# A hybrid decoder layer with product-key expert gathers: two more buffer rows from gather 9, low weight parts first, w_out in two loads

## Chip, cores and metric

One Trainium2 chip, 8 cores. Each core computes 128 of the 1024 tokens, in two pieces of 64. The metric is the device time in microseconds (us) of the slowest core.

## Reference

```python
D_MODEL, SEQ, DEPTH = 1024, 1024, 1      # float32
PEER_HEADS, N_KEYS, PEER_TOPK = 8, 128, 16

x = x + hybrid_mixer(rmsnorm(x, norm1_g), w_in, ...)
#   z = h @ w_in; differential attention (4 heads, causal), a gated conv module and a short
#   gated conv; x + concat(attention, conv, short conv) @ w_out
x = x + peer(rmsnorm(x, norm2_g), wq, keys, u_tab, v_tab)

def peer_chunk(xc):                      # for each token and each of 8 heads
    q = (xc @ wq).reshape(PEER_CHUNK, PEER_HEADS, 2, PEER_QDIM // 2)
    sub = jnp.einsum("thcd,hcnd->thcn", q, keys)
    s_top, i_top = lax.top_k(sub, PEER_TOPK)
    cand = s_top[:, :, 0, :, None] + s_top[:, :, 1, None, :]
    sel_s, sel_i = lax.top_k(cand.reshape(..., 256), PEER_TOPK)
    eid = i1 * N_KEYS + i2               # the two lists' indices at sel_i
    g = jax.nn.softmax(sel_s, axis=-1)
    act = jax.nn.gelu(jnp.einsum("thkd,td->thk", u_tab[eid], xc), approximate=False)
    return jnp.einsum("thk,thkd->td", g * act, v_tab[eid])
```

## The kernel before

A prologue (PROLOGUE) projects keys and values of the 8 token tiles with TensorE, each float32 product as three (high x high, high x low, low x high part), does the attention and convolutions of the first piece, multiplies by w_out, and chooses the first experts. Then come 128 slots, one for each gather: an indirect DMA of GpSimd fetches 128 rows of 8 KB (u and v of one expert for each token and head), VectorE takes the dot product with u (L1493), ScalarE makes the gate and the diagonal matrix, and TensorE adds the gated v to the sum (L930). Between these, AT_SLOT places the rest: late value tiles, the second piece's attention, and the further choices of experts. The buffers of the gathered rows (1 MB each) lie on the place of the key and value weights: four over the key weights, four over the value weights, which join the ring at gather 14. A row is loaded once the last product that reads its weights is done, and again once its sum is done. w_out (4 MB) is one load, issued when the convolutions' output is ready and all token tiles are squared.

Of the kernel before, what the change touches and what calls it, by code (L numbers as in the profile page):

```python
# [13 lines left out]
P = 128  # L14
# [50 lines left out]


# [3 lines left out]
OPEN = 14  # L70
# [10 lines left out]
def row_places():  # L81
    place, before, loads, count, last = [], [], [], {}, {}
    for g in range(PIECES * SLOTS):
        free = KEY_ROWS + VALUE_ROWS * (g >= OPEN)
        b = min(free, key=lambda i: (last.get(i, -1), i))
        place.append(b)
        before.append(last.get(b))
        last[b] = g
        count[b] = count.get(b, 0) + 1
        loads.append(count[b])  # L90
    return place, before, loads
# [4 lines left out]
AT_ONCE = len(KEY_ROWS)  # L96

# [136 lines left out]
PROLOGUE = [('warm', 0), ('split_part', 0), ('split_w', 0, 0), ('split_w', 0, 1), ('split_part', 1), ('split_w', 0, 2), ('split_w', 0, 3), ('split_x', 1), ('split_w', 0, 4), ('split_w', 0, 5), ('split_w', 0, 6), ('split_w', 0, 7), ('key', 0, 0), ('key', 0, 1), ('warm', 1), ('key', 0, 2), ('key', 0, 3), ('key', 1, 0), ('key', 0, 4), ('key', 1, 1), ('key', 0, 5), ('key', 1, 2), ('key', 0, 6), ('key', 1, 3), ('key', 0, 7), ('key', 1, 4), ('key', 1, 5), ('own_square',), ('split_w', 1, 0), ('split_w', 1, 1), ('split_w', 1, 2), ('split_w', 1, 3), ('key', 1, 6), ('key', 1, 7), ('own',), ('split_w', 1, 4), ('own_root',), ('split_w', 1, 5), ('value', 0, 0), ('value', 1, 0), ('value', 0, 1), ('value', 1, 1), ('value', 0, 2), ('value', 0, 3), ('split_w', 1, 6), ('value', 1, 2), ('split_w', 1, 7), ('value', 0, 4), ('value', 1, 3), ('token_rms', 0), ('key_sums', 0), ('conv_in', 0), ('value', 1, 4), ('value', 0, 5), ('key_norm', 0), ('value', 1, 5), ('value', 0, 6), ('key_sums', 1), ('turn_k', 0), ('value', 0, 7), ('value_out', 0), ('key_norm', 1), ('value', 1, 6), ('turn_k', 1), ('split_x', 2), ('value', 1, 7), ('conv_in', 1), ('conv_in', 2), ('value', 2, 0), ('value_out', 1), ('glu',), ('key', 2, 0), ('taps', 0), ('key', 2, 1), ('taps', 1), ('split_x', 3), ('conv_in', 3), ('taps', 2), ('taps', 3), ('q',), ('token_rms', 1), ('token_rms', 2), ('key', 3, 0), ('conv_in', 4), ('key', 3, 1), ('key', 2, 2), ('value', 2, 1), ('constants',), ('q_norm',), ('key', 3, 2), ('key', 3, 3), ('key', 2, 3), ('short',), ('key', 2, 4), ('split_x', 4), ('key', 2, 5), ('key', 3, 4), ('key', 2, 6), ('value', 2, 2), ('key', 3, 5), ('key', 2, 7), ('key', 3, 6), ('key_sums', 2), ('turn_q',), ('value', 2, 3), ('ln_mean',), ('key', 3, 7), ('value', 2, 4), ('key_norm', 2), ('value', 2, 5), ('value', 2, 6), ('value', 2, 7), ('key_sums', 3), ('value_out', 2), ('ln_var',), ('turn_k', 2), ('value', 3, 0), ('value', 3, 1), ('key', 4, 0), ('value', 3, 2), ('key_norm', 3), ('value', 3, 3), ('value', 3, 4), ('turn_k', 3), ('key', 4, 1), ('key', 4, 2), ('value', 3, 5), ('key', 4, 3), ('value', 3, 6), ('scores', 0, 0), ('token_rms', 3), ('max', 0, 0), ('scores', 0, 1), ('split_x', 5), ('value', 3, 7), ('key', 4, 4), ('key', 4, 5), ('exp', 0, 0), ('max', 0, 1), ('fold', 0, 0), ('value_out', 3), ('turn_probs', 0, 0), ('key', 4, 6), ('key', 4, 7), ('copy_probs', 0, 0), ('outputs', 0, 0), ('exp', 0, 1), ('scores', 0, 2), ('fold', 0, 1), ('turn_probs', 0, 1), ('head_out', 0, 0), ('head_mean', 0, 0), ('key_sums', 4), ('key', 5, 0), ('copy_probs', 0, 1), ('scores', 0, 3), ('outputs', 0, 1), ('key', 5, 1), ('max', 0, 2), ('key', 5, 2), ('head_out', 0, 1), ('exp', 0, 2), ('key', 5, 3), ('fold', 0, 2), ('max', 0, 3), ('turn_probs', 0, 2), ('exp', 0, 3), ('head_mean', 0, 1), ('w_out', 0, 0), ('fold', 0, 3), ('key', 5, 4), ('copy_probs', 0, 2), ('outputs', 0, 2), ('head_out', 0, 2), ('add_head', 0, 0), ('w_out', 0, 1), ('head_mean', 0, 2), ('turn_probs', 0, 3), ('add_head', 0, 1), ('w_out_conv', 0, 0), ('split_x', 6), ('w_out', 0, 2), ('add_head', 0, 2), ('w_out_conv', 0, 1), ('copy_probs', 0, 3), ('outputs', 0, 3), ('key_norm', 4), ('head_out', 0, 3), ('w_out_conv', 0, 2), ('w_out_conv', 0, 3), ('head_mean', 0, 3), ('key', 5, 5), ('w_out_conv', 1, 0), ('add_conv', 0), ('w_out_conv', 1, 1), ('w_out', 0, 3), ('key', 5, 6), ('add_head', 0, 3), ('add_x', 0), ('w_out_conv', 1, 2), ('w_out_conv', 1, 3), ('turn_h2', 0), ('key', 5, 7), ('split_x', 7), ('copy_h2', 0), ('query', 0, 0, 0), ('add_conv', 1), ('query', 0, 0, 1), ('turn_k', 4), ('query', 0, 0, 2), ('key_sums', 5), ('query', 0, 0, 3), ('rms_sum', 0), ('key', 6, 0), ('norm2', 0), ('copy_query', 0, 0), ('turn_query', 0, 0), ('copy_turned', 0, 0), ('key', 7, 0), ('match', 0, 0), ('key', 6, 1), ('copy_match', 0, 0), ('key', 7, 1), ('choose', 0, 0, 0), ('key', 6, 2), ('key', 7, 2), ('choose', 0, 0, 1), ('key', 6, 3), ('key', 7, 3), ('key', 6, 4), ('choose', 0, 0, 2), ('choose', 0, 0, 3), ('key', 7, 4), ('choose', 0, 0, 5), ('key', 6, 5), ('key', 7, 5), ('key', 6, 6), ('key', 7, 6), ('key', 6, 7), ('key', 7, 7), ('key_norm', 5), ('choose', 0, 0, 4), ('key_sums', 6), ('spread', 0), ('h2', 0), ('choose', 0, 0, 6), ('turn_k', 5)]  # L234
# [93 lines left out]


def build(nc, a, table, out):  # L330
    mem = Memory(nc, DMA_SCRATCH + 128, nc.sbuf_usable_end)

    at = mem.at
    w_kv, w_lo = mem.parts("w_kv", [P, 2, KT, DA])
    w_hi = mem.sb("w_hi", [P, 2, KT, DA], F32R)
    over = Memory(nc, at, mem.at)
    places = [over.sb(f"rows{i}", [P, 2 * D]) for i in range(8)]
    rows = places[0:5:4] + places[1:6:4] + places[2:4] + places[6:8]  # L340
# [78 lines left out]
    pick = mem.sb("pick", [P, 2, TOPK, TOPK], BF16)  # L419
    best, best_at = mem.sb("best", [P, 2, TOPK]), mem.sb("best_at", [P, 2, TOPK], U32)  # L420
    best_id = mem.sb("best_id", [P, 2, TOPK], BF16)
    sel, sel_at = mem.sb("sel", [P, TOPK]), mem.sb("sel_at", [P, TOPK], U32)
    sel_ab, rank_ab = mem.sb("sel_ab", [P, 2, TOPK], U32), mem.sb("rank_ab", [P, 2, TOPK])
    chosen = mem.sb("chosen", [P, 2, TOPK])
    gate_sum = mem.sb("gate_sum", [P, 1])
    expert = mem.sb("expert", [P, PIECES * SLOTS], U32)
    gate, act_in = mem.sb("gate", [P, PIECES * SLOTS]), mem.sb("act_in", [P, SLOTS])
    act_out = mem.sb("act_out", [P, SLOTS])
    diag = [mem.sb(f"diag{i}", [P, T]) for i in range(DIAGS)]
    ident, ident_dup = mem.sb("ident", [P, P]), mem.sb("ident_dup", [P, P])  # L430
    ident_b, iota16 = mem.sb("ident_b", [P, P], BF16), mem.sb("iota16", [P, TOPK], BF16)
# [11 lines left out]
    with ExitStack() as ctx:  # L443
# [26 lines left out]
        def empty(*job):  # L470
# [1092 lines left out]
```

## Time and profile before

| | us |
|---|---|
| median of 3 runs | 577.55 (576.57 to 585.01) |
| the profiled execution | 578.77 |
| its span, slowest core (the eight: 569.3 to 577.0) | 577.0 |
| busy: TensorE, VectorE, ScalarE, GpSimd | 441.0, 316.8, 229.2, 162.4 |
| first gather issued | 145.15 |
| last gathered row landed | 569.99 |
| share of the chain that ended last: DMA, PE, DVE | 45%, 34%, 11% |

The span is that of the profiled execution on the slowest core. An engine's busy time is a sum over the whole span. The prologue and the slots have different limits, so stretches are read apart. The granted clock of TensorE is a share of full speed.

### The profile page before, as it was taken

Reading aid. Unit: us, or ns where it says so; the run is one execution under the profiler, and the core shown is the slowest. Engines: PE = TensorE matmul, PEld = TensorE weight load, DVE = VectorE, ACT = ScalarE, POOL = GpSimd, SP = SyncE. Lnnn points to the kernel's source line nnn. Section 1 sums busy time; section 2 is a strip of 40 time slices with the busy share of each in tenths; the row PEclk is TensorE's granted clock in tenths of the full one; section 3 lists DMA queues with packets and bytes.
Section 4 is the critical chain, followed back from the end, with each engine's and each line's share of the span. In section 5 each row is a group of like instructions: output and inputs, shape, how many; then the busy total and the mean of one; then the engine's idle time right before and its main releaser. Section 6 shows DMA issues by size and latency. Waiting matters only on the chain.

```text
span 577.0 us, 5911 instructions; the slowest of 8 cores (569.3 to 577.0 us)
## 1 busy us (share of the span) xinstructions
PE 441.0 (76%) x1870; PEld 211.2 (37%) x1870; DVE 316.8 (55%) x780; ACT 229.2 (40%) x595; POOL 162.4 (28%) x175
## 2 busy tenths in 40 slices
PE   6999999899999785979557657457565745665685
PEld 5789687646655342535113113001210301001011
DVE  2756973234834756555683764763664375443433
ACT  3853447203434365573443343342224324222222
POOL 3020120101453252224434324223233333233210
PEclk8999999889999888699868857755955775555579
DMA  7999685513799999999999999999999999999994
GB/s 218 321 321 291 196 267 174 173 56 147 261 306 300 342 308 339 335 335 336 333 338 335 333 328 332 327 344 325 335 332 326 336 327 336 335 332 336 332 331 175
DMA packets 25551, 170.94 MB, mean 296 GB/s; under 512 B 3248, under 2 KB 3504, under 8 KB 7600
## 3 DMA queue, kind: packets, MB, share of 16 engines
q0 software_dynamic: 18432, 134.23, 69.4%
q1 hardware_dynamic: 6944, 36.21, 19.2%
q10 hardware_dynamic: 144, 0.13, 0.3%
q8 instruction: 15, 0.25, 0.2%
q14 instruction: 16, 0.13, 0.1%
HBM read 170.03 MB, written 0.52 MB: 296 GB/s over the span
## 4 chain that ended last, share of the span: by engine, by line
DMA 45%; PE 34%; DVE 11%; ACT 5%; issue 4%; POOL 0%; SPq 0%; POOLq 0%; DVEq 0%; ACTq 0%
DMA rows<-in_table,expert 41%; PE out_ps L930 7%; PE out_ps L799 6%; PE wide_ps L799 6%; DVE rows L1493 5%; PE turn_ps L766 4%; DMA w_out<-in_w_out 3%; PE turn_ps L855 2%; PE turn_ps L897 2%; DMA w_kv<-in_w_kv 1%; PE wide_ps L829 1%; PE wide_ps L774 1%; PE turn_ps L838 1%; ACT act_out L1138 1%; DVE best_at L1431 1%
## 5 line engine op out<-in xcount | busy, mean ns | idle before, releaser
L930 PE MATMUL out_ps<-rows,diag 128*64 128x512 f32 x512 | 193.8, 856 | 120.9 <-ACT diag L1141 115.3
L1493 DVE CUSTOM_DVE_ANT_0 rows<-rows,h 128x1024 f32<-128x1024 f32 x128 | 156.0, 1224 | 145.2 <-DMA rows<-in_table,expert 142.5
L703 POOL DMA_INDIRECT rows<-in_table,expert x128 | 132.5, 1035 | 262.9 <-PE out_ps L930 237.4
L930 PEld LDWEIGHTS out_ps<-rows,diag 128*64 128x64 f32 x512 | 34.0, 172 | 247.1 <-ACT diag L1141 224.2
L1136 ACT ACTIVATE act_out<-act_in 128x1 f32<-128x1 f32 x119 | 24.0, 202 | 205.4 <-DVE act_in L1493 205.3
L1141 ACT ACTIVATE diag<-ident_dup,act_out 128x64 f32<-128x64 f32 x119 | 41.4, 348 | 3.9
L1138 ACT ACTIVATE act_out<-act_out,gate 128x1 f32<-128x1 f32 x119 | 35.0, 294 | 3.9
L708 POOL TENSOR_TENSOR group_r<-group_r,minus_half 128x8 f32<-128x8 f32 x9 | 15.7, 1750 | 52.5 <-DVE group_r L1270 52.4
L766 PE MATMUL turn_ps<-own,w_conv 128*128 128x188 f32 (+2 forms) x160 | 21.6, 294 | 0.0
L766 PEld LDWEIGHTS turn_ps<-own,w_conv 128*128 128x128 f32 x160 | 21.5, 190 | 0.3
L799 PE MATMUL out_ps<-w_hi,x_hi 128*128 128x512 f32 x40 | 16.9, 422 | 4.3 <-DVE w_kv_lo L1376 4.2
L897 PE MATMUL turn_ps<-wq_pair,h2T 128*64 128x256 f32 x128 | 17.8, 428 | 0.1
L799 PE MATMUL out_ps<-w_hi,x_t_lo 128*128 128x512 f32 x40 | 16.1, 403 | 0.0
L799 PE MATMUL out_ps<-w_kv_lo,x_hi 128*128 128x512 f32 x40 | 16.1, 402 | 0.0
L1230 DVE SCALAR_TENSOR_TENSOR conv<-glu,conv_columns,conv 128x128 f32<-128x128 f32 x60 | 15.9, 342 | 0.0
L829 PEld LDWEIGHTS wide_ps<-fold,prob 128*128 128x128 f32 x96 | 13.9, 226 | 4.7 <-issue 2.8
L1136 ACT ACT_TABLE_LOAD x12 | 15.4, 1283 | 0.2
L708 POOL TENSOR_TENSOR head_r<-head_r,minus_half 128x1 f32<-128x1 f32 x8 | 4.6, 579 | 36.7 <-DVE head_r L1330 36.6
L829 PE MATMUL wide_ps<-fold,prob 128*128 128x64 f32 x96 | 14.8, 313 | 0.3 <-DVE fold L1324 0.3
L799 PE MATMUL out_ps<-w_hi,x_ahead_hi 128*128 128x512 f32 x32 | 14.5, 452 | 0.0
L838 PEld LDWEIGHTS turn_ps<-probT,values 128*128 128x128 f32 x96 | 12.5, 203 | 4.6 <-issue 3.0
L819 PE MATMUL wide_ps<-kT,q_diag 128*128 128x512 f32 x24 | 14.1, 704 | 0.0
(211 smaller groups left out, 627.8 us busy)
## 6 DMA issues: line engine op xcount, KB each, us to landing
w_conv<-in_w_conv SPq DMA_DIRECT2D x5, 1024.0 KB, 19.5
x_tok<-in_x_tok SPq DMA_DIRECT2D x8, 512.0 KB, 10.6
wq_pair<-in_wq SPq DMA_DIRECT2D x2, 2048.0 KB, 13.5
w_out<-in_w_out SPq DMA_DIRECT2D x1, 4096.0 KB, 17.5
w_kv<-in_w_kv SPq DMA_DIRECT2D x7, 512.0 KB, 14.1
x_t<-in_x_t SPq DMA_DIRECT2D x4, 512.0 KB, 5.8
w_q<-in_w_q SPq DMA_DIRECT2D x1, 2048.0 KB, 25.3
x_ahead<-in_x_t SPq DMA_DIRECT2D x4, 512.0 KB, 6.4
```

The costliest lines, as they stand in the source:

```text
L703: pool.indirect_dma_start(rows[b][:], None, table, bass.IndirectOffsetOnAxis(ap=expert[:, g:g + 1], axis=0)).then_inc(gathered[b], 16)
L708: return pool.tensor_tensor(of if to is None else to, of, minus_half[:].broadcast_to(of.shape), ALU.pow)
L766: last = pe.matmul(place("conv_in", j)[:, i * COLS + first:(i + 1) * COLS], w_conv[CONV_PLACE[j]][:, k, i * P:(i + 1) * P], own[:, k, firs ...
L799: last = pe.matmul(place(kind, n)[:, 0:DA], x_part[:, k], w_part[:, c, k], start=(k == 0 and i == 0), stop=(k == KT - 1 and i == 2))
L829: last = pe.matmul(place("turn_probs", s, h)[:, b * T:(b + 1) * T], prob[:, b * P:(b + 1) * P], fold[h % 2][:], start=True, stop=True)
L838: last = pe.matmul(place("outputs", s, h)[:, 0:T], values[:, b, h * DV:(h + 1) * DV], probT[:, h % 2, b], start=(b == 0), stop=(b == block ...
L897: last = pe.matmul(place(*job)[par * T:(par + 1) * T, 0:2 * P], h2T[s][:, k % (HALF // P), k // (HALF // P)], wq_places[p][:, k, par * 2 * ...
L930: last = pe.matmul(sum_place(g // SLOTS, half), diag[g % DIAGS][:], rows[ROW_PLACE[g]][:, D + half * HALF:D + (half + 1) * HALF], start=Fa ...
L1136: then(act.activation(at, act_in[:, g % SLOTS:g % SLOTS + 1], ACT.Gelu))
L1138: then(act.activation(at, at, ACT.Copy, scale=gate[:, g:g + 1]))
L1141: act.activation(into, ident_dup[:, 0:T], ACT.Copy, scale=at).then_inc(diag_ready, 1)
L1493: dve.tensor_tensor_reduce(out=row[:, 0:D], in0=row[:, 0:D], in1=h2[g // SLOTS][:], scale=1.0, scalar=0.0, op0=ALU.mult, op1=ALU.add, accu ...
```

## The change

- The last key tiles (6 and 7) and the last value tiles (7 and the repeated 4) take all products with the low weight parts in their first two steps, and the high parts after that. The places of the rows are renumbered, so that rows 0 and 1 lie over the low key parts and rows 4 and 5 over the low value parts; each row waits for the step that is the last to read its place. Rows 4 and 5 join the ring at gather 9, rows 6 and 7 at gather 14.
- w_out comes in two loads of 2 MB, the part for the heads first, issued after six of the eight token tiles are squared, and the part for the convolutions after all eight.
- The first expert number is written as soon as the first indices are known: the largest sum is that of the two largest. Gather 0 waits for it alone.
- The last gather is two indirect loads, its u half and then its v half, with a semaphore each; the dot product waits for the first, the sum for the second. The filling matmuls behind the sum before the last one are left out.
- The first half of the output is stored from ScalarE's queue, the second from SyncE's.
- PROLOGUE and AT_SLOT, the lists of steps, have the same kinds of step in another order (the lists aren't shown): among others, key tile 5 is taken up before tile 4's last step, w_out for the first three heads comes ahead of the rest of tile 5, `spread` and `h2` of the first piece stand right behind its first match, value tile 4 starts at slot 6 (before: 9) and value tile 7 ends at slot 6 (before: 8).

```diff
+LOW_BLOCKS = [[0, 1, 2, 3], [4, 5, 6, 7]] + [[]] * 6
+HIGH_BLOCKS = [[], [], [0, 1], [2, 3], [4], [5], [6], [7]]
...
-OPEN = 14
+OPEN = (9, 14)
...
-        free = KEY_ROWS + VALUE_ROWS * (g >= OPEN)
+        free = KEY_ROWS + VALUE_ROWS[:2] * (g >= OPEN[0]) + VALUE_ROWS[2:] * (g >= OPEN[1])
...
-    rows = places[0:5:4] + places[1:6:4] + places[2:4] + places[6:8]
+    rows = places[0:2] + places[4:6] + places[2:4] + places[6:8]
...
             sp.wait_ge(conv_out_ready, 2)
+            sp.wait_ge(tok_squared, TT - 2)
+            sp.dma_start(w_out[:, 0:HEADS], a["w_out"][:, 0:HEADS]).then_inc(w_out_heads_loaded, 16)
             sp.wait_ge(tok_squared, TT)
-            sp.dma_start(w_out[:], a["w_out"]).then_inc(w_out_loaded, 16)
+            sp.dma_start(w_out[:, HEADS:], a["w_out"][:, HEADS:]).then_inc(w_out_conv_loaded, 16)
...
-                for i in range(2):
-                    half = slice(i * HALF, (i + 1) * HALF)
-                    sp.wait_ge(out_kept[i], s + 1)
-                    sp.dma_start(out[s * T:(s + 1) * T, half], out_sb[i * T:(i + 1) * T, :]).then_inc(stored, 16)
+                sp.wait_ge(out_kept[1], s + 1)
+                sp.dma_start(out[s * T:(s + 1) * T, HALF:], out_sb[T:P]).then_inc(stored, 16)
...
+            def row(b, g):
+                pool.indirect_dma_start(rows[b][:], None, table,
+                                        bass.IndirectOffsetOnAxis(ap=expert[:, g:g + 1], axis=0)).then_inc(gathered[b], 16)
+
+            def half_row(b, half, signal):
+                pool.indirect_dma_start(rows[b][:, half * D:(half + 1) * D], None, table.rearrange("e (h d) -> (e h) d", h=2),
+                                        bass.IndirectOffsetOnAxis(ap=last_halves[:, half:half + 1], axis=0)).then_inc(signal, 16)
+
             def gather(g):
-                if g == 0:
-                    pool.wait_ge(expert_ready, 1)
+                if g < 2:
+                    pool.wait_ge(expert_ready, g + 1)
                 elif g == TOPK // 2:
-                    pool.wait_ge(expert_ready, 2)
+                    pool.wait_ge(expert_ready, 3)
                 elif g % TOPK == 0:
-                    pool.wait_ge(expert_ready, g // TOPK + 2)
+                    pool.wait_ge(expert_ready, g // TOPK + 3)
                 b, before = ROW_PLACE[g], ROW_BEFORE[g]
                 if before is not None:
                     pool.wait_ge(summed, before + 1)
-                elif b in KEY_ROWS[:2]:
-                    pool.wait_ge(keys_halved, 1)
+                elif b in KEY_ROWS[:3]:
+                    pool.wait_ge(key_weights_passed, b + 1)
                 elif b in KEY_ROWS:
                     pool.wait_ge(*full("key", LATE[2]))
+                elif b in VALUE_ROWS[:3]:
+                    pool.wait_ge(value_weights_passed, b - VALUE_ROWS[0] + 1)
                 else:
                     pool.wait_ge(*full("value", LATE_VALUES[-1]))
-                pool.indirect_dma_start(rows[b][:], None, table,
-                                        bass.IndirectOffsetOnAxis(ap=expert[:, g:g + 1], axis=0)).then_inc(gathered[b], 16)
+                if g == LAST:
+                    pool.wait_ge(halves_ready, 1)
+                    half_row(b, 0, last_u_gathered)
+                    half_row(b, 1, last_v_gathered)
+                else:
+                    row(b, g)
...
-                for i, (x_part, w_part) in enumerate(((upper, w_hi), (upper, w_lo), (lower, w_hi))):
-                    last = pe.matmul(place(kind, n)[:, 0:DA], x_part[:, k], w_part[:, c, k],
-                                     start=(k == 0 and i == 0), stop=(k == KT - 1 and i == 2))
-                if (kind, n, k) == ("key", LATE[2], KT // 2 - 1):
-                    last.then_inc(keys_halved, 1)
+                if (kind == "key" and n in LATE[1:]) or (kind == "value" and n in LATE_VALUES[2:]):
+                    products = [(upper, w_lo, j) for j in LOW_BLOCKS[k]] + [(x_part, w_hi, j) for j in HIGH_BLOCKS[k] for x_part in (upper, lower)]
+                else:
+                    products = [(upper, w_hi, k), (upper, w_lo, k), (lower, w_hi, k)]
+                for i, (x_part, w_part, j) in enumerate(products):
+                    last = pe.matmul(place(kind, n)[:, 0:DA], x_part[:, j], w_part[:, c, j],
+                                     start=(k == 0 and i == 0), stop=(k == KT - 1 and i == len(products) - 1))
+                if kind == "key" and n == LATE[2] and k in (0, 1, 3):
+                    last.then_inc(key_weights_passed, 1)
+                if kind == "value" and n == LATE_VALUES[-1] and k in (0, 1, 3):
+                    last.then_inc(value_weights_passed, 1)
...
             def project_head(s, h):
-                pe.wait_ge(w_out_loaded, 16)
+                pe.wait_ge(w_out_heads_loaded, 16)
                 project_out(("w_out", s, h), mixed_a[:, h], h)
 
             def project_conv(s, i):
                 if i == 0:
-                    pe.wait_ge(w_out_loaded, 16)
+                    pe.wait_ge(w_out_conv_loaded, 16)
...
             def expert_sum(g):
                 pe.wait_ge(diag_ready, g + 1)
+                if g == LAST:
+                    pe.wait_ge(last_v_gathered, 16)
                 for half in range(2):
                     last = pe.matmul(sum_place(g // SLOTS, half), diag[g % DIAGS][:],
                                      rows[ROW_PLACE[g]][:, D + half * HALF:D + (half + 1) * HALF], start=False, stop=(g % SLOTS == SLOTS - 1))
                 last.then_inc(summed, 1)
-                if PIECES * SLOTS - AT_END <= g < PIECES * SLOTS - 1:
+                if PIECES * SLOTS - AT_END <= g < PIECES * SLOTS - 2:
...
+                act.wait_ge(out_kept[0], s + 1)
+                act.dma_start(out[s * T:(s + 1) * T, 0:HALF], out_sb[0:T]).then_inc(stored, 16)
...
+            def expert_of(i, some):
+                dve.scalar_tensor_tensor(expert[:, i * TOPK + some.start:i * TOPK + some.stop], chosen[:, 0, some], float(N_KEYS), chosen[:, 1, some],
+                                         ALU.mult, ALU.add).then_inc(expert_ready, 1)
...
                 if part == 1 and halves:
                     some = lists[0]
+                    dve.tensor_copy(chosen[:, :, 0:1], best_at[:, :, 0:1])
                     then(dve.tensor_copy(best_id[:, :, some], best_at[:, :, some]))
+                    expert_of(i, slice(0, 1))
                     then(dve.tensor_tensor(cand8[:].rearrange("p (a b) -> p a b", a=8), best[:, 0, some].unsqueeze(2).broadcast_to([P, 8, 8]),
                                            best[:, 1, some].unsqueeze(1).broadcast_to([P, 8, 8]), ALU.add))
                     select(0, cand8)
-                    pick_experts(i, some, 3)
+                    pick_experts(i, some, 3, known=1)
...
+                    if i == PIECES * PAIRS - 1:
+                        dve.wait_ge(expert_ready, i + 3)
+                        then(dve.tensor_scalar(last_halves[:, 0:1], expert[:, LAST:LAST + 1], 1, None, ALU.logical_shift_left))
+                        dve.tensor_scalar(last_halves[:, 1:2], last_halves[:, 0:1], 1, None, ALU.bitwise_or).then_inc(halves_ready, 1)
...
-                dve.wait_ge(gathered[ROW_PLACE[g]], 16 * ROW_LOADS[g])
+                if g == LAST:
+                    dve.wait_ge(last_u_gathered, 16)
+                else:
+                    dve.wait_ge(gathered[ROW_PLACE[g]], 16 * ROW_LOADS[g])
```

## Rows read from the trace of the kernel before

**Rows 1.** Busy time by stretch, core 4: us, engines, clock, DMA share, GB/s

```profile
104.00:110.00 6.00, 4.34 (x31) 3.49 (x30) 1.71 (x6) 2.15 (x7) 1.44 (x2) 1.00 0.88 279
...
110.00:125.00 15.00, 14.79 (x63) 8.15 (x59) 4.33 (x6) 2.18 (x6) 0.55 (x1) 0.66 0.12 37
...
160.00:170.00 10.00, 10.00 (x46) 5.11 (x47) 3.07 (x5) 3.11 (x10) 5.14 (x4) 1.00 0.94 283
...
230.00:560.00 330.00, 220.69 (x784) 65.17 (x784) 180.66 (x428) 122.27 (x374) 106.99 (x106) 0.67 0.99 333
```

**Rows 2.** Timeline of the first choice of experts: start us, us, engine, operation

```profile
141.23 0.29 DVE L1431 FIND_INDEX8 best_at<-best,sub 128x8 uint32<-128x128 f32 x1
...
144.15 0.17 DVE L1417 SCALAR_TENSOR_TENSOR expert<-chosen 128x8 uint32<-128x8 f32 x1
```

**Rows 3.** The chain of waits that ended last: start us, us, what

```profile
92.00 17.46 DMA w_out<-in_w_out
...
571.97 1.10 PE out_ps L930 x4
```

More of the change, by code:

```diff
@@ L96 @@
 AT_ONCE = len(KEY_ROWS)
+LAST = PIECES * SLOTS - 1
 def gathers_after():
@@ new lines @@
+PROLOGUE = [('warm', 0), ('split_part', 0), ('split_w', 0, 0), ('split_w', 0, 1), ('split_part', 1), ('split_w', 0, 2), ('split_w', 0, 3), ('split_x', 1), ('split_w', 0, 4), ('split_w', 0, 5), ('split_w', 0, 6), ('split_w', 0, 7), ('key', 0, 0), ('key', 0, 1), ('warm', 1), ('key', 0, 2), ('key', 0, 3), ('key', 1, 0), ('key', 0, 4), ('key', 1, 1), ('key', 0, 5), ('key', 1, 2), ('key', 0, 6), ('key', 1, 3), ('key', 0, 7), ('key', 1, 4), ('key', 1, 5), ('own_square',), ('split_w', 1, 0), ('split_w', 1, 1), ('split_w', 1, 2), ('split_w', 1, 3), ('key', 1, 6), ('key', 1, 7), ('own',), ('split_w', 1, 4), ('own_root',), ('split_w', 1, 5), ('value', 0, 0), ('value', 1, 0), ('value', 0, 1), ('value', 1, 1), ('value', 0, 2), ('value', 0, 3), ('split_w', 1, 6), ('value', 1, 2), ('split_w', 1, 7), ('value', 0, 4), ('value', 1, 3), ('token_rms', 0), ('key_sums', 0), ('conv_in', 0), ('value', 1, 4), ('value', 0, 5), ('key_norm', 0), ('value', 1, 5), ('value', 0, 6), ('key_sums', 1), ('turn_k', 0), ('value', 0, 7), ('value_out', 0), ('key_norm', 1), ('value', 1, 6), ('turn_k', 1), ('split_x', 2), ('value', 1, 7), ('conv_in', 1), ('conv_in', 2), ('value', 2, 0), ('value_out', 1), ('glu',), ('key', 2, 0), ('taps', 0), ('key', 2, 1), ('taps', 1), ('split_x', 3), ('conv_in', 3), ('taps', 2), ('taps', 3), ('q',), ('token_rms', 1), ('token_rms', 2), ('key', 3, 0), ('conv_in', 4), ('key', 3, 1), ('key', 2, 2), ('value', 2, 1), ('constants',), ('q_norm',), ('key', 3, 2), ('key', 3, 3), ('key', 2, 3), ('short',), ('key', 2, 4), ('split_x', 4), ('key', 2, 5), ('key', 3, 4), ('key', 2, 6), ('value', 2, 2), ('key', 3, 5), ('key', 2, 7), ('key', 3, 6), ('key_sums', 2), ('turn_q',), ('value', 2, 3), ('ln_mean',), ('key', 3, 7), ('value', 2, 4), ('key_norm', 2), ('value', 2, 5), ('value', 2, 6), ('value', 2, 7), ('key_sums', 3), ('value_out', 2), ('turn_k', 2), ('ln_var',), ('value', 3, 0), ('value', 3, 1), ('key_norm', 3), ('value', 3, 2), ('key', 4, 0), ('value', 3, 3), ('key', 4, 1), ('value', 3, 4), ('key', 4, 2), ('turn_k', 3), ('value', 3, 5), ('key', 4, 3), ('token_rms', 3), ('value', 3, 6), ('scores', 0, 0), ('scores', 0, 1), ('max', 0, 0), ('value', 3, 7), ('split_x', 5), ('exp', 0, 0), ('max', 0, 1), ('key', 4, 4), ('key', 4, 5), ('fold', 0, 0), ('turn_probs', 0, 0), ('value_out', 3), ('exp', 0, 1), ('key', 4, 6), ('copy_probs', 0, 0), ('fold', 0, 1), ('scores', 0, 2), ('max', 0, 2), ('key', 5, 0), ('outputs', 0, 0), ('turn_probs', 0, 1), ('key', 5, 1), ('copy_probs', 0, 1), ('exp', 0, 2), ('key', 5, 2), ('scores', 0, 3), ('head_out', 0, 0), ('max', 0, 3), ('key', 5, 3), ('head_mean', 0, 0), ('outputs', 0, 1), ('fold', 0, 2), ('turn_probs', 0, 2), ('key', 5, 4), ('head_out', 0, 1), ('copy_probs', 0, 2), ('head_mean', 0, 1), ('key', 4, 7), ('exp', 0, 3), ('w_out', 0, 0), ('add_head', 0, 0), ('fold', 0, 3), ('outputs', 0, 2), ('head_out', 0, 2), ('w_out', 0, 1), ('head_mean', 0, 2), ('turn_probs', 0, 3), ('copy_probs', 0, 3), ('add_head', 0, 1), ('w_out', 0, 2), ('w_out_conv', 0, 0), ('add_head', 0, 2), ('w_out_conv', 0, 1), ('key_sums', 4), ('outputs', 0, 3), ('head_out', 0, 3), ('w_out_conv', 0, 2), ('head_mean', 0, 3), ('w_out_conv', 0, 3), ('w_out', 0, 3), ('add_conv', 0), ('w_out_conv', 1, 0), ('w_out_conv', 1, 1), ('w_out_conv', 1, 2), ('w_out_conv', 1, 3), ('add_head', 0, 3), ('add_x', 0), ('turn_h2', 0), ('split_x', 6), ('key', 5, 5), ('copy_h2', 0), ('key', 5, 6), ('key', 5, 7), ('query', 0, 0, 0), ('query', 0, 0, 1), ('key_norm', 4), ('add_conv', 1), ('query', 0, 0, 2), ('split_x', 7), ('turn_k', 4), ('query', 0, 0, 3), ('rms_sum', 0), ('norm2', 0), ('copy_query', 0, 0), ('key', 6, 0), ('turn_query', 0, 0), ('key', 7, 0), ('copy_turned', 0, 0), ('match', 0, 0), ('spread', 0), ('key', 6, 1), ('key_sums', 5), ('copy_match', 0, 0), ('h2', 0), ('choose', 0, 0, 0), ('key', 7, 1), ('choose', 0, 0, 1), ('choose', 0, 0, 2), ('key', 6, 2), ('key', 7, 2), ('key_norm', 5), ('key', 6, 3), ('choose', 0, 0, 3), ('key', 7, 3), ('choose', 0, 0, 5), ('key', 6, 4), ('key', 7, 4), ('key', 6, 5), ('key', 7, 5), ('key', 6, 6), ('choose', 0, 0, 4), ('turn_k', 5), ('key', 7, 6), ('key', 6, 7), ('key_sums', 6), ('key', 7, 7), ('choose', 0, 0, 6)]
@@ new lines @@
+AT_SLOT = [[('value', 5, 0), ('value', 5, 1), ('value', 5, 2), ('value', 5, 3), ('value', 5, 4), ('key_norm', 6)], [('value', 5, 5), ('key_sums', 7), ('value', 5, 6), ('value', 5, 7), ('turn_k', 6), ('value_out', 5)], [('value', 6, 0), ('value', 6, 1)], [('value', 6, 2), ('value', 6, 3), ('query', 0, 1, 0)], [('split_x', 8), ('value', 6, 4), ('value', 6, 5)], [('value', 6, 6), ('value', 6, 7), ('key_norm', 7), ('value_out', 6), ('value', 7, 0), ('value', 7, 1)], [('value', 4, 0), ('value', 4, 1), ('value', 7, 2), ('value', 7, 3), ('value', 7, 4), ('value', 7, 5), ('value', 7, 6), ('value', 7, 7), ('value_out', 7), ('query', 0, 1, 1)], [], [], [('query', 0, 1, 2), ('value', 4, 2), ('turn_k', 7), ('query', 0, 1, 3)], [('value', 4, 3), ('copy_query', 0, 1), ('turn_query', 0, 1), ('value', 4, 4), ('copy_turned', 0, 1), ('match', 0, 1), ('value', 4, 5), ('copy_match', 0, 1), ('value', 4, 6), ('value', 4, 7)], [('choose', 0, 1, 0), ('keep_gain',), ('choose', 0, 1, 1), ('choose', 0, 1, 2), ('choose', 0, 1, 3), ('choose', 0, 1, 4), ('scores', 1, 0), ('value_out', 4)], [], [], [('max', 1, 0), ('exp', 1, 0), ('choose', 0, 1, 5), ('fold', 1, 0), ('choose', 0, 1, 6), ('scores', 1, 1)], [('max', 1, 1), ('query', 0, 2, 0), ('turn_probs', 1, 0)], [('query', 0, 2, 1), ('query', 0, 2, 2), ('query', 0, 2, 3), ('copy_probs', 1, 0)], [('copy_query', 0, 2), ('turn_query', 0, 2), ('copy_turned', 0, 2), ('match', 0, 2), ('copy_match', 0, 2)], [('exp', 1, 1), ('choose', 0, 2, 0), ('choose', 0, 2, 1), ('fold', 1, 1), ('choose', 0, 2, 2), ('outputs', 1, 0)], [('head_out', 1, 0), ('choose', 0, 2, 3), ('head_mean', 1, 0), ('choose', 0, 2, 4), ('w_out', 1, 0), ('choose', 0, 2, 5)], [('add_head', 1, 0), ('turn_probs', 1, 1), ('copy_probs', 1, 1), ('scores', 1, 2)], [('max', 1, 2)], [('outputs', 1, 1), ('head_out', 1, 1), ('exp', 1, 2)], [('fold', 1, 2), ('scores', 1, 3), ('max', 1, 3), ('choose', 0, 2, 6), ('head_mean', 1, 1), ('w_out', 1, 1)], [('add_head', 1, 1), ('turn_probs', 1, 2), ('copy_probs', 1, 2), ('exp', 1, 3), ('fold', 1, 3), ('outputs', 1, 2)], [], [('head_out', 1, 2), ('head_mean', 1, 2), ('w_out', 1, 2), ('add_head', 1, 2)], [], [('turn_probs', 1, 3), ('query', 0, 3, 0), ('copy_probs', 1, 3)], [('outputs', 1, 3), ('query', 0, 3, 1), ('head_out', 1, 3)], [], [('query', 0, 3, 2), ('head_mean', 1, 3)], [('query', 0, 3, 3), ('copy_query', 0, 3), ('turn_query', 0, 3)], [('copy_turned', 0, 3)], [], [('match', 0, 3), ('copy_match', 0, 3), ('w_out', 1, 3), ('choose', 0, 3, 0)], [('choose', 0, 3, 1)], [('add_head', 1, 3), ('add_x', 1), ('choose', 0, 3, 2), ('choose', 0, 3, 3)], [], [('choose', 0, 3, 4), ('choose', 0, 3, 5)], [('turn_h2', 1)], [], [('copy_h2', 1)], [('choose', 0, 3, 6)], [], [('query', 1, 0, 0), ('query', 1, 0, 1)], [('query', 1, 0, 2), ('query', 1, 0, 3), ('rms_sum', 1), ('norm2', 1), ('copy_query', 1, 0)], [('turn_query', 1, 0), ('copy_turned', 1, 0)], [('match', 1, 0), ('copy_match', 1, 0), ('spread', 1), ('h2', 1), ('choose', 1, 0, 0)], [('choose', 1, 0, 1)], [('choose', 1, 0, 2)], [('choose', 1, 0, 3)], [('choose', 1, 0, 4)], [('choose', 1, 0, 5)], [('choose', 1, 0, 6)], [], [], [('query', 1, 1, 0), ('query', 1, 1, 1)], [('query', 1, 1, 2), ('query', 1, 1, 3), ('copy_query', 1, 1)], [('turn_query', 1, 1), ('copy_turned', 1, 1)], [('match', 1, 1), ('copy_match', 1, 1), ('choose', 1, 1, 0)], [('choose', 1, 1, 1)], [('choose', 1, 1, 2)], [], [('choose', 1, 1, 3)], [], [('choose', 1, 1, 4)], [('choose', 1, 1, 5)], [], [('choose', 1, 1, 6)], [], [], [], [('query', 1, 2, 0), ('query', 1, 2, 1)], [('query', 1, 2, 2), ('query', 1, 2, 3), ('copy_query', 1, 2)], [('turn_query', 1, 2), ('copy_turned', 1, 2)], [('match', 1, 2), ('copy_match', 1, 2), ('choose', 1, 2, 0)], [('choose', 1, 2, 1)], [('choose', 1, 2, 2)], [], [('choose', 1, 2, 3)], [], [('choose', 1, 2, 4)], [('choose', 1, 2, 5)], [], [('choose', 1, 2, 6)], [], [], [], [('query', 1, 3, 0), ('query', 1, 3, 1)], [('query', 1, 3, 2), ('query', 1, 3, 3), ('copy_query', 1, 3)], [('turn_query', 1, 3), ('copy_turned', 1, 3)], [('match', 1, 3), ('copy_match', 1, 3), ('choose', 1, 3, 0)], [('choose', 1, 3, 1)], [('choose', 1, 3, 2)], [], [('choose', 1, 3, 3)], [], [('choose', 1, 3, 4)], [('choose', 1, 3, 5)], [], [('choose', 1, 3, 6)], [], [], [], [], [], [], [], [], [], [], [], [], [], [], [], [], [], [], [], [], [], [], [], [], [], []]
@@ L424, in build @@
     chosen = mem.sb("chosen", [P, 2, TOPK])
-    gate_sum = mem.sb("gate_sum", [P, 1])
+    gate_sum, last_halves = mem.sb("gate_sum", [P, 1]), mem.sb("last_halves", [P, 2], U32)
     expert = mem.sb("expert", [P, PIECES * SLOTS], U32)
@@ L483, in build @@
         x_tok_loaded = [sem(f"x_tok_loaded{i}") for i in range(4)]
-        w_out_loaded, keys_loaded, gain2_loaded = sem("w_out_loaded"), sem("keys_loaded"), sem("gain2_loaded")
+        w_out_heads_loaded, w_out_conv_loaded, keys_loaded, gain2_loaded = sem("w_out_heads_loaded"), sem("w_out_conv_loaded"), sem("keys_loaded"), sem("gain2_loaded")
         x_own_loaded, part_ready, gain_kept = [sem(f"x_own_loaded{s}") for s in range(PIECES)], sem("part_ready"), sem("gain_kept")
@@ L496, in build @@
             sem("fold_ready"), sem("head_squared"), sem("head_copied"), sem("head_mean_ready"), sem("head_asked"), sem("head_root"), sem("x_added"))
-        max_ready, scaled_ready, keys_halved = sem("max_ready"), sem("scaled_ready"), sem("keys_halved")
+        max_ready, scaled_ready, key_weights_passed = sem("max_ready"), sem("scaled_ready"), sem("key_weights_passed")
+        value_weights_passed = sem("value_weights_passed")
         x_mid_ready, rms2_squared, rms2_asked, rms2_root, h2_ready = (
@@ L502, in build @@
         gathered = [sem(f"gathered{i}") for i in range(ROWS)]
+        halves_ready, last_u_gathered, last_v_gathered = sem("halves_ready"), sem("last_u_gathered"), sem("last_v_gathered")
         dotted, gate_ready, diag_ready, summed = sem("dotted"), sem("gate_ready"), sem("diag_ready"), sem("summed")
@@ L1400, in norm2, with pick_experts @@
                 dve.sem_inc(drains("rms_sum", s), 1)
-            def pick_experts(i, some, bits=4):
+            def expert_of(i, some):
+                dve.scalar_tensor_tensor(expert[:, i * TOPK + some.start:i * TOPK + some.stop], chosen[:, 0, some], float(N_KEYS), chosen[:, 1, some],
+                                         ALU.mult, ALU.add).then_inc(expert_ready, 1)
+            def pick_experts(i, some, bits=4, known=0):
                 n, w = some.stop - some.start, 2 ** bits
@@ L1416, in pick_experts @@
                 then(dve.tensor_reduce(chosen[:, :, some], pick[:, :, some, 0:w], AX.X, ALU.add))
-                dve.scalar_tensor_tensor(expert[:, i * TOPK + some.start:i * TOPK + some.stop], chosen[:, 0, some], float(N_KEYS), chosen[:, 1, some],
-                                         ALU.mult, ALU.add).then_inc(expert_ready, 1)
+                expert_of(i, slice(some.start + known, some.stop))
             def choose(s, p, part):
```

2 lines of the change are left out of this document (removed).

## Prediction

> From the first gather on, the DMA engines bound the kernel: 333 GB/s at a share of 0.99 from 230 to 560 us, while TensorE and VectorE are busy two thirds of that time or less [rows 1]. The 128 gathers move 134 MB of fixed size, so time is saved only where this stream starts earlier, runs fuller or ends with less behind it.
>
> Start. The first indices are found at 141.5 us, but the gather waits for eight expert numbers, done at 144.3 [rows 2]. With number 0 written straight from the first index, two short operations later, gather 0 starts about 2.3 us earlier. Ahead of it the path is TensorE's, which is nearly full: its one stall is for w_out, whose 17.46 us load lands at 109.5 [rows 3], and costs 1.7 us (4.34 of 6 us busy) [rows 1]. Half the load, issued two token tiles sooner, lands well before; I take off 1.7 us. Behind the stall the granted clock was 0.66 for 15 us [rows 1], so up to 5 us of it were slow clock; I count half, 2.5 us. The key tiles' low parts first add some 0.4 us.
>
> Stream. With four rows the share was 0.94 at 283 GB/s in 160 to 170 us [rows 1]; two more rows at gather 9 come after that, and fill perhaps 0.8 us. Bytes and steady rate stay.
>
> End. The last row lands at 569.99 and its last matmuls start at 571.97 [rows 3]. With the u half landing first, dot and gelu run under the v half: 2.0 us less. The split store is worth little, 0.2 us.
>
> Sum: 2.3 + 1.7 + 2.5 - 0.4 + 0.8 + 2.0 + 0.2 = 9.1 us, from 577.5 to about 568.4 us. It all passes to the end because the stream has no slack.
>
> The strongest way to the other side: the reordered prologue and early slots put TensorE work or a value tile's load before a product that VectorE waits for, the first gathers start no earlier and the ring stalls between gathers 5 and 12; then the time would be about 580 us.
>
> I predict 568.4 us, 563 to 574, with chances of 0.25 for faster by over 2% (under 566.0), 0.72 within and 0.03 slower.

## The result and the profile after

The changed kernel took 575.6 us (median of 42 runs) against 577.6 us for the kernel before (median of 42 runs on the same chip): the ratio is 0.9964, with a 95% interval from 0.9953 to 0.9975. The gain is clear of the noise and is 2.0 us, where 9.1 us were forecast and 563 to 574 us was the range. Executions in which the cores of a die ran at a lower clock and took some 20 us longer are left out of the ratios and of all means over cores.

The table has the profiled executions. "Mean" is the mean over the eight cores, each read from its own timeline or packets; "MB to come" is what a core's DMA engines still had to move.

| | before | after |
|---|---|---|
| span of the slowest core, us | 577.0 | 573.1 |
| spans of the cores, us | 569.3 to 577.0 | 566.4 to 573.1 |
| mean span over the cores, timed runs, us | 572.17 (28 runs, from the experiments' series) | 571.16 (40 runs) |
| first gather issued, mean, us | 141.0 | 136.2 |
| first dot product, mean, us | 148.5 | 146.8 |
| MB to come at 200 us, mean | 121.7 | 120.7 |
| from the last row's landing to the end, mean, us | 7.3 | 5.9 |

Busy time by stretch of the changed kernel, slowest core (6); columns as in [rows 1]:

```profile
104.00:110.00 6.00, 6.00 (x37) 4.33 (x36) 1.33 (x4) 2.34 (x9) 0.62 (x1) 1.00 0.27 112
110.00:125.00 15.00, 14.89 (x87) 7.14 (x85) 6.80 (x14) 3.62 (x11) 3.27 (x4) 1.00 0.28 89
...
160.00:170.00 10.00, 9.93 (x45) 5.37 (x44) 3.58 (x7) 3.21 (x8) 3.20 (x3) 1.00 0.89 260
...
175.00:200.00 25.00, 16.70 (x85) 7.85 (x87) 15.88 (x48) 8.63 (x27) 6.85 (x7) 0.91 0.99 334
...
230.00:560.00 330.00, 219.02 (x784) 65.09 (x784) 177.25 (x419) 121.61 (x374) 109.86 (x106) 0.68 0.99 332
```

The stall for w_out and the slow clock behind it are gone (6.00 us busy, clock 1.00), w_out has landed before 110 us, and the stream at 230 to 560 us runs as before. At 160 to 170 us it runs below its later rate, as before.

The choice of experts and the first gathers of the changed kernel, same core, from the timeline:

```profile
136.99 0.29 DVE L1465 FIND_INDEX8 best_at<-best,sub 128x8 uint32<-128x128 f32 x1
...
137.59 0.16 DVE L1434 SCALAR_TENSOR_TENSOR expert<-chosen 128x1 uint32<-128x1 f32 x1
...
138.05 1.18 POOL L695 DMA_INDIRECT rows<-in_table,expert  x1 [0.27 <-DVE expert L1434]
...
140.27 0.17 DVE L1434 SCALAR_TENSOR_TENSOR expert<-chosen 128x7 uint32<-128x7 f32 x1
...
140.71 0.94 POOL L695 DMA_INDIRECT rows<-in_table,expert  x1 [1.48 <-DVE expert L1434]
...
147.42 0.94 POOL L695 DMA_INDIRECT rows<-in_table,expert  x1 [3.17 <-PE turn_ps L824]
...
148.60 1.22 DVE L1536 CUSTOM_DVE_ANT_0 rows<-rows,h 128x1024 f32<-128x1024 f32 x1
```

The first number is there 2.7 us ahead of the other seven and gather 0 starts with it. Between the first index (ended at 137.28) and the first dot product (148.60) stand 11.3 us of VectorE's list of choices; none of it has become shorter. The fourth gather (147.42) waited for neither of the two; it had to wait 3.17 us until TensorE was done with the key weights under its row.

The end of the chain that ended last, changed kernel, start us, us, what:

```profile
548.08 18.17 DMA rows<-in_table,last_halves
566.25 0.02 issue
566.28 0.04 DVE rows L1536
566.31 1.11 issue
...
568.24 1.10 PE out_ps L959 x4
```

The u half is there at 566.25 and the last matmuls start 1.99 us later, the same distance as from the whole row before (569.99 to 571.97). What has become shorter is the wait for the rest: the chain hangs on the u half now, which lands ahead of the v half.

### The profile page after: what moved, and what is told of

Read it like the earlier page. It is cut to its first block, busy times and chain, and to the rows that moved or that the text cites. A ratio compares the mean times of both kernels' runs of the same rounds, so it can differ in the third digit from the quotient of the medians.

```text
span 573.1 us, 5906 instructions; the slowest of 8 cores (566.4 to 573.1 us)
## 1 busy us (share of the span) xinstructions
PE 435.8 (76%) x1860; PEld 210.8 (37%) x1866; DVE 317.3 (55%) x784; ACT 226.6 (40%) x593; POOL 169.0 (29%) x176
## 4 chain that ended last, share of the span: by engine, by line
DMA 41%; PE 34%; DVE 11%; ACT 8%; issue 4%; SPq 1%; POOL 1%; DVEq 0%; ACTq 0%; POOLq 0%
DMA rows<-in_table,expert 36%; PE out_ps L959 7%; PE out_ps L824 5%; PE wide_ps L824 5%; DVE rows L1536 5%; PE turn_ps L787 4%; DMA rows<-in_table,last_halves 3%; DMA own<-in_own_t 2%; PE turn_ps L882 2%; PE turn_ps L924 2%; PE wide_ps L856 2%; PE turn_ps L865 1%; PE wide_ps L795 1%; ACT act_out L1167 1%; PE turn_ps L824 1%
## 5 line engine op out<-in xcount | busy, mean ns | idle before, releaser
L695 POOL DMA_INDIRECT rows<-in_table,expert x127 | 136.0, 1071 | 259.0 <-PE out_ps L959 222.9
L865 PEld LDWEIGHTS turn_ps<-probT,values 128*128 128x128 f32 x96 | 14.5, 235 | 6.6 <-issue 5.6
L924 PE MATMUL turn_ps<-wq_pair,h2T 128*64 128x256 f32 x128 | 16.5, 403 | 0.0
L865 PE MATMUL turn_ps<-probT,values 128*128 128x64 f32 x96 | 15.5, 324 | 0.7 <-ACT probT L1088 0.7
L856 PEld LDWEIGHTS wide_ps<-fold,prob 128*128 128x128 f32 x96 | 12.7, 210 | 4.3 <-issue 3.6
L824 PE MATMUL wide_ps<-w_hi,x_hi 128*128 128x512 f32 x32 | 13.6, 424 | 0.8 <-DVE w_kv_lo L1407 0.8
```

The lines of the kernel that those rows point to most:

```text
L695: pool.indirect_dma_start(rows[b][:], None, table, bass.IndirectOffsetOnAxis(ap=expert[:, g:g + 1], axis=0)).then_inc(gathered[b], 16)
L824: last = pe.matmul(place(kind, n)[:, 0:DA], x_part[:, j], w_part[:, c, j], start=(k == 0 and i == 0), stop=(k == KT - 1 and i == len(produ ...
L856: last = pe.matmul(place("turn_probs", s, h)[:, b * T:(b + 1) * T], prob[:, b * P:(b + 1) * P], fold[h % 2][:], start=True, stop=True)
L865: last = pe.matmul(place("outputs", s, h)[:, 0:T], values[:, b, h * DV:(h + 1) * DV], probT[:, h % 2, b], start=(b == 0), stop=(b == block ...
L924: last = pe.matmul(place(*job)[par * T:(par + 1) * T, 0:2 * P], h2T[s][:, k % (HALF // P), k // (HALF // P)], wq_places[p][:, k, par * 2 * ...
```

## The experiments

The theory after the two traces: (A) the first gather's earlier start is not used, since the stream can run only four rows ahead of the first dot product; the rest of the start's gain is the stall for w_out; and the end gives 1 to 1.6 us.

### w_out in two loads, alone

The kernel before with this edit, and with TensorE's waits for w_out set to the load that each product needs:

```diff
+            sp.wait_ge(tok_squared, TT - 2)
+            sp.dma_start(w_out[:, 0:HEADS], a["w_out"][:, 0:HEADS]).then_inc(w_out_heads_loaded, 16)
             sp.wait_ge(tok_squared, TT)
-            sp.dma_start(w_out[:], a["w_out"]).then_inc(w_out_loaded, 16)
+            sp.dma_start(w_out[:, HEADS:], a["w_out"][:, HEADS:]).then_inc(w_out_conv_loaded, 16)
```

> The kernel before, with w_out in two loads and nothing else. Theory A (the slowest core before is one whose TensorE stalled for w_out and then ran at a granted clock of about 0.5 for 15 us; the gain of the whole change on the slowest core is the removal of this): no core shows the stall, the first gather starts at 137 to 139 us on all eight cores, the first dot product at 145 to 147, and the time falls by 2 to 4 us, ratio 0.993 to 0.997. Rival B (what the prologue saves is lost in the stream behind it, and the gain comes from the end): the time falls by under 1 us, ratio 0.998 to 1.000.

Measured: 576.78 us against 577.32 us for the kernel before in the same series, ratio 0.9987 (0.9967 to 1.0008). The trace is much as theory A has it: no stall, clock 1.00 at 110 to 125 us on all cores, mean first gather 137.7 us and mean first dot product 145.3 us, though the cores lie further apart than expected (first gathers 135.9 to 140.1 us). Busy time by stretch of its slowest core (3, span 574.4):

```profile
104.00:110.00 6.00, 6.00 (x40) 4.59 (x39) 2.46 (x7) 2.15 (x7) 1.32 (x2) 1.00 0.55 209
110.00:125.00 15.00, 14.79 (x81) 6.73 (x81) 6.24 (x10) 3.86 (x9) 1.09 (x2) 1.00 0.19 54
175.00:200.00 25.00, 20.60 (x87) 9.28 (x84) 16.74 (x49) 8.65 (x25) 6.76 (x7) 0.93 0.99 320
```

But the time is nearly unchanged, and so is the mean span over the cores of the timed runs (572.13 against 572.17 us). The theory's price was wrong, and the ratio lies in rival B's range: curing the stall gave about 0.5 us, and no gain at all is inside the interval. Either a gain at the start is lost behind it, or the stall is not what a usual execution has. The last two runs below tell these apart.

### Gather 0 waits for eight numbers again

The changed kernel with:

```diff
-                if g < 2:
-                    pool.wait_ge(expert_ready, g + 1)
+                if g == 0:
+                    pool.wait_ge(expert_ready, 1)
...
-                    expert_of(i, slice(0, 1))
...
-                    pick_experts(i, some, 3, known=1)
+                    pick_experts(i, some, 3)
```

> The changed kernel, with gather 0 waiting for eight expert numbers again, as before the change. Theory A (the stream can run only four rows ahead of the first dot product, and that one stands behind VectorE's list of choices): first gather about 2.5 us later, the first dot product where it was (146 to 148 us), and the time within 0.6 us of the changed kernel's 575.6, ratio 0.995 to 0.998 to the kernel before. Rival B (the start of the first gather passes to the end of the stream): 2 to 2.6 us slower than the changed kernel, ratio 1.000 to 1.001.

Measured: 575.73 us, ratio 0.9970 (0.9950 to 0.9990), against 575.60 us for the changed kernel. The first gather came 2.2 us later (mean 138.4 us), the first dot product not (mean 146.6 us), and the bytes to come at 200 us were 120.9 MB against 120.7. Theory A holds: the early first number is worth nothing that these runs can resolve. From the timeline of its slowest core, VectorE's part:

```profile
135.81 0.28 DVE L1465 FIND_INDEX8 best_at<-best,sub 128x8 uint32<-128x128 f32 x1
138.72 0.17 DVE L1434 SCALAR_TENSOR_TENSOR expert<-chosen 128x8 uint32<-128x8 f32 x1
...
147.41 1.21 DVE L1534 CUSTOM_DVE_ANT_0 rows<-rows,h 128x1024 f32<-128x1024 f32 x1
```

### The last gather as one load

The changed kernel with:

```diff
-                if g == LAST:
-                    pool.wait_ge(halves_ready, 1)
-                    half_row(b, 0, last_u_gathered)
-                    half_row(b, 1, last_v_gathered)
-                else:
-                    row(b, g)
+                row(b, g)
```

and the waits of the dot product and of the sum as for every other row.

> The changed kernel, with the last gather as one load of 8 KB rows again. Theory A (the split last gather saves what the dot product, gate and diagonal took behind the last landing, and costs a little of it in a later last landing): 1 to 1.6 us slower than the changed kernel, ratio to the kernel before 0.998 to 0.9995, and the last row lands 0.3 to 0.8 us earlier than the last v half did. Rival (the tail gave the full 2.0 us that the prediction took for it): 1.8 to 2.2 us slower, ratio 0.9995 to 1.0005.

Measured: 577.76 us, ratio 0.9998 (0.9978 to 1.0018): the whole gain is gone, 2.1 us, nearer to the rival's number. Two readings temper it. The last row landed at 564.2 us on the mean, 0.4 us earlier than the last packets of the changed kernel (564.7), as theory A said. And the end of the chain on core 1, the slowest (574.1 us), shows one more cost, which is not the gather's:

```profile
566.31 0.02 issue
566.33 0.04 DVE rows L1522
566.37 1.11 issue
...
568.29 2.00 PE out_ps L952 x4
```

The last four matmuls took 2.00 us here and 1.53 and 1.67 us on two more cores, against 1.10 us on all cores of the changed kernel and of the kernel before: the change dropped the filling matmuls behind the sum before the last, and with a whole row to wait for TensorE idled for 1.4 to 1.9 us just ahead of them on all eight cores (0.2 us in the changed kernel), and on three of the eight the granted clock fell to 0.50 before they were done. So some of the 2.1 us on the slowest core, up to 0.9, is this. The mean span over the timed runs rose by 1.1 us (571.16 to 572.25), which is in theory A's range.

### The old order of steps

The changed kernel with the two lists of steps of the kernel before:

```diff
-PROLOGUE = [the changed list]
+PROLOGUE = [the list of the kernel before]
-AT_SLOT = [the changed list]
+AT_SLOT = [the list of the kernel before]
```

> The changed kernel with the lists PROLOGUE and AT_SLOT of the kernel before: the two loads of w_out, the low parts first, the early first number, the ring and the split last gather stay. Theory A (the new order of the steps brings nothing by itself once w_out comes early): the time is within 1 us of the changed kernel's, ratio 0.995 to 0.998 to the kernel before; the value tile that frees row 4 comes three slots later, so gather 9 waits. Rival C (the new order carries the gain, since rows 4 and 5 can be used from gather 9 only with it): ratio 0.999 to 1.002.

Measured: 583.97 us, ratio 1.0104 (1.0074 to 1.0134), 8.4 us slower than the changed kernel. Theory A fell in this point, and rival C's range (up to 1.002) was too low as well. The first dot product is at 146.3 us (mean), so the start is fine. GpSimd's gathers and the stretches of the slowest core (6) show what is not:

```profile
166.52 1.03 POOL L695 DMA_INDIRECT rows<-in_table,expert  x1 [2.95 <-issue]
180.65 0.95 POOL L695 DMA_INDIRECT rows<-in_table,expert  x1 [13.10 <-PE out_ps L824]
```

```profile
170.00:180.00 10.00, 9.36 (x44) 4.09 (x43) 4.08 (x7) 3.11 (x10) 0.00 (x0) 1.00 0.46 163
180.00:190.00 10.00, 3.21 (x18) 1.98 (x16) 1.24 (x2) 0.52 (x3) 4.73 (x5) 0.90 0.68 186
```

Gather 9 is assigned to row 4 and waits 13.1 us for the value tile that frees it, while rows of the old four come free; the DMA engines are busy at shares of 0.46 and 0.68 for 20 us. So the wider ring needs the value tiles earlier than the old order has them, or it costs more than it can bring. In the new order value tile 4 begins at slot 6; that this one step is enough was not tried by itself.

### A delay ahead of the first choice of experts

The changed kernel with:

```diff
                 begin("match", s, p)
+                if s == p == 0:
+                    for _ in range(20):
+                        pe.matmul(place("match", s, p)[:, 0:HALF], ident_b[:], mask[:, 0], start=True, stop=True)
```

> The changed kernel, with 20 matmuls of 512 columns (about 0.22 us each, 4.3 us together) put on TensorE ahead of the first product with the keys, so that the choice of experts, the first gather and the first dot product all come later. Theory D (behind the start the stream has no slack: what the start loses, the end loses): 3.8 to 4.6 us slower than the changed kernel, ratio 1.003 to 1.0045 to the kernel before; then the start that the change won was given back by other parts of it. Theory E (the start passes to the end only in part, since the early part of the stream runs below its later rate anyway and the two cores of a pair lend each other bandwidth): 0 to 2.5 us slower, ratio 0.9965 to 1.001.

This series ran on another chip, where the kernel before takes 570.34 us. Measured: 572.30 us, ratio 1.0040 (1.0015 to 1.0065), where the changed kernel has 0.9964 on the first chip: 0.76% of 570.3 us, or 4.3 us. The changed kernel itself was not run on this chip, so the comparison goes by ratios, and means over cores, to the kernel before. By the mean over cores and timed runs, the delayed kernel stands 2.65 us over the kernel before and the changed kernel 1.01 us under it: 3.66 us, while the first dot product moved from 146.8 to 150.4 us, by 3.6. Theory D holds: what the first dot product loses, the end loses.

### The kernel before, profiled again

> The kernel before, unchanged, profiled once more. In its first profile four of eight cores, one in each pair (0 and 1, 2 and 3, 4 and 5, 6 and 7), stalled for w_out, ran at half clock behind it and ended at 575.5 to 577.0 us, the others at 569.3 to 570.2. If that is the usual picture, again one core of each pair shows a granted clock of 0.5 to 0.75 at 110 to 116 us and a first gather at 142 us or later, and the mean of the eight spans is near 573. If it was an unusual execution, fewer cores show it and the mean is near 572.2, the mean of the cores over the timed executions of this kernel.

Measured: 570.12 us, on the second chip too. The mean of the spans can't be compared across chips (565.7 us here; 565.84 over 12 timed runs), but the rest can. No core fell below clock 1.00 at 110 to 125 us, the first gathers were issued at 135.5 to 139.5 us (mean 137.6) and the first dot products came at 145.1 us on the mean. Its slowest core (2):

```profile
104.00:110.00 6.00, 5.53 (x36) 4.12 (x35) 1.96 (x8) 2.15 (x7) 1.75 (x2) 1.00 0.75 306
110.00:125.00 15.00, 14.79 (x83) 7.43 (x83) 6.43 (x10) 3.17 (x9) 1.09 (x2) 1.00 0.19 54
175.00:200.00 25.00, 21.05 (x88) 9.41 (x85) 15.50 (x48) 9.21 (x28) 8.29 (x8) 0.93 0.98 318
```

The stall is still there on three cores, at most 1.1 us long, and the clock does not fall behind it. In the first profile five cores stalled, by 0.9 to 2.7 us, and four of them lost their clock; that was not the usual picture. On the first chip itself the timed runs say the same: curing the stall alone moved the median by 0.5 us and the mean over the cores by nothing. And in none of the 28 timed runs of the kernel before on that chip do the two cores of a pair lie more than 5.2 us apart on the mean, where in the first profile it was 6.5 us.

## Why the prediction was wrong: its start was priced on an unusual execution, and one gain there had no taker

The forecast was 568.4 us from 577.5, in seven terms; the change brought 2.0 us (575.6 us, ratio 0.9964). What bounds the kernel was read rightly, and so was the claim that the stream of gathers behind the start has no slack: with 4.3 us of matmuls put ahead of the first choice of experts the changed kernel became 4.3 us slower by the ratios, and 3.7 us by the mean over the cores. The main cause of the small gain is that the first dot product, from which the stream of gathers is paced, did not come earlier. It stands at 146.8 us in the changed kernel. In the kernel before it stood at 148.5 us in the profile that the forecast was read from, but at 145.1 us in a second one (on another chip), and at 145.3 us with w_out in two loads as the only change (means over eight cores).

- **The stall for w_out and the slow clock behind it: forecast 1.7 and 2.5 us, measured about 0.5, with zero inside the interval.** This is the step that failed most. In the profile that it was read from, five of eight cores stalled for w_out, by 0.9 to 2.7 us; on the four with 1.4 us or more the clock fell behind it (to 0.50 to 0.53 at 110 to 116 us on three of them, 0.74 on one), and those four ended at 575.5 to 577.0 us, the others at 569.3 to 570.2. In a second profile of the same kernel no core lost its clock, and three stalled for 1.1 us or less. That one was taken on a chip whose gathers run 1% faster, so the timed runs on the first chip count for more: the kernel before with w_out in two loads and nothing else took 576.78 us against 577.32, and its mean over the cores was 572.13 us against 572.17 (28 timed runs). The profiled execution had 573.0 us, which two of those 28 reached. There was a small sign of it beforehand: the profiled execution took 578.77 us where the median was 577.55. The Trainium skill says of TensorE's clock (page "TensorE: Matmul & The Clock Gate", Part 1) that in one and the same kernel the number of slow matmuls at its start varies from run to run. Here the stalls were of other lengths too, so the two profiles don't tell chance from length.
- **The early first expert number: forecast 2.3 us, measured 0.** This step failed too. The number did start the first gather 2.2 us earlier. With that undone in the changed kernel the time was 575.73 us against 575.60, and the first dot product at 146.6 us against 146.8. The four rows that may be in flight fill while VectorE works through 11.3 us of choices; the fifth gather needs the first sum. The prediction took the first gather for the head of the path, and it is the first dot product.
- **The low weight parts first: forecast 0.4 us of cost, and it was more; the new order of steps, forecast at nothing, cost some too.** The first dot product came 1.5 us later than with two loads of w_out alone (146.8 against 145.3 us), and nearly all of this lies ahead of the first index (sought at 134.9 against 133.5 us). With the old order of steps but all else changed the dot product came at 146.3 us and the index at 134.3. So about 1.0 us came with the low parts, and 0.5 with the order, where TensorE is idle for 0.7 us between 60 us and the first index, and 0.3 in the other two kernels. These are single profiles, whose cores lie 4 to 5 us apart; three kernels with the new order have 146.6 to 146.8.
- **Two more rows from gather 9: forecast 0.8 us, and about that.** From 175 to 200 us a core moved 8.33 MB in the changed kernel and 8.05 MB with two loads alone: 0.28 MB, at 333 GB/s 0.85 us. No run had the two rows alone, so the part of the new order in it is not known. By 175 us the changed kernel had 0.15 MB more to come (129.05 against 128.90), by 200 us 0.13 MB less (120.72 against 120.85): up to there all parts together are worth 0.4 us.
- **The end: forecast 2.0 and 0.2 us, measured about 1.0.** From the last landing to the end it was 7.3 us and is 5.9 us (means), 1.4 less. The dot product and the gate did not vanish; they run from the landing of the u half, which comes ahead of the v half by no more than half a row's transfer, 0.5 MB at 333 GB/s or 1.6 us. And the two half loads land later than one whole: at 564.7 us, where the changed kernel with the last gather as one load had its last row at 564.2. With that one load the changed kernel took 577.76 us, all of its gain gone; up to 0.9 us of that belongs to the last matmuls at a lower clock, since that kernel lacks the filling matmuls.

So, for a usual execution: the first dot product is 1.5 us later than with two loads of w_out alone, and by 200 us the stream has made that good and 0.4 us more. About half of the recovery is at the very first release of a row, as the timelines of core 2 show, first with two loads alone, then the changed kernel:

```profile
144.96 1.23 DVE L1495 CUSTOM_DVE_ANT_0 rows<-rows,h 128x1024 f32<-128x1024 f32 x1
145.81 1.28 ACT L1138 ACT_TABLE_LOAD   x1
147.11 0.20 ACT L1138 ACTIVATE act_out<-act_in 128x1 f32<-128x1 f32 x1
```

```profile
145.04 1.28 ACT L1165 ACT_TABLE_LOAD   x1
146.30 1.22 DVE L1536 CUSTOM_DVE_ANT_0 rows<-rows,h 128x1024 f32<-128x1024 f32 x1
147.56 0.20 ACT L1165 ACTIVATE act_out<-act_in 128x1 f32<-128x1 f32 x1 [1.24 <-DVE act_in L1536]
```

ScalarE loads its table for the gate while the first dot product is already running, and the gate starts 2.15 us after the dot product's start; in the changed kernel the table is there as it starts, and the gate starts after 1.26 us, on all eight cores. So the fifth gather, which needs the first sum, is only 0.6 us later (150.9 against 150.3 us), the ninth is 0.2 us earlier (164.2 against 164.4), and the fourteenth, in the wider ring, 4.7 us (176.8 against 181.5; all means). No run changed the place of the table load alone.

Of the 0.4 us nothing is left at the last landing (564.7 us against 564.3 with two loads alone): the two half loads cost 0.4 of the difference, and where the rest went no run tells. What remains is the 1.4 us behind the landing, and 1.4 less 0.3 to 0.4 is the 1.0 us by which the mean over the cores fell in the timed runs. The slowest core, which is what counts, fell by 2.0. Open is where its further 1.0 us comes from. The two cores of a pair lie less far apart in the changed kernel (2.2 us on the mean over the timed runs, before 4.0), but that is not what gives it: with the early first number undone they lie 3.3 us apart and the time is the same (575.73 us).

The strongest way to the other side that the prediction named, a ring that stalls between gathers 5 and 12 for want of a value tile, is real, but not in this change: with the old order of steps put back into the changed kernel, gather 9 waited 13.1 us and the time was 583.97 us. The new order is what keeps it away.

## What to carry to other kernels

Price a stall on the slowest core only after asking whether a usual execution has it: compare the profiled execution with the median, and the cores of one profile with each other, and take a second profile if four of eight cores show what the others don't. Where a stream runs through a ring of buffers, ask whether its start is the first load or the first release of a buffer; here it was the release, and an earlier first load only filled the ring sooner. Splitting the last transfer saves the smaller of two things, the work that can start on the first part and the time that the second part takes to arrive; and two loads can land later than one (here by 0.4 us).

## What the runs showed of the hardware

The DMA rate of a core depends on its neighbour. While both cores of a pair (0 and 1, 2 and 3, and so on) streamed, each moved 333 GB/s with its DMA engines 99% busy, and an 8 KB packet took 388 to 390 ns on the mean (400 to 560 us). In the kernel before, core 3 finished early and core 2 late; these are their stretches, core 2 first and then core 3:

```profile
560.00:565.00 5.00, 3.21 (x15) 0.76 (x13) 2.17 (x5) 1.58 (x6) 0.00 (x0) 1.00 0.97 390
```

```profile
145.00:150.00 5.00, 5.00 (x23) 3.17 (x22) 2.96 (x6) 3.69 (x9) 1.38 (x2) 1.00 0.93 382
560.00:565.00 5.00, 3.17 (x15) 0.70 (x12) 2.26 (x4) 1.34 (x5) 0.00 (x0) 1.00 0.12 48
```

With the other one at 48 GB/s, core 2 moved 390 GB/s, at a share of 0.97; and core 3 moved 382 GB/s at 145 to 150 us, when core 2 was still at 133 GB/s. So a busy share of 0.99 did not mean that the engines themselves were the limit, and a core that falls behind gets some of it back at the end. The Trainium skill has this as a rule (page "HBM Reference", Specifications): the two cores of a domain share its bandwidth, about 358 GB/s each with both streaming. The trace agrees with the sharing and measures 333 GB/s for these gathers on one chip; on the other, where the same kernel is 7 us faster, it measures 336 to 337.

A stall of 1.66 us of TensorE, with no other wait over 0.2 us from 85 to 125 us, was followed by a granted clock of 0.52 over 110 to 116 us on core 4, next to the lower of its two levels (1.2 of 2.4 GHz). Stalls of 1.4 to 2.7 us on three more cores were followed by a fall too; stalls of 0.9 us on core 0 and of 0.4 to 1.1 us in another execution were not.
